# A low half of the weights made before, not after, the convolution in VectorE's queue

### Which function is being tuned?

```
h = rmsnorm(x, g_mix)
proj = h @ w_in
y = b + sum(xx[:, k:k + L] * w[k] for k in range(4))        # causal_dwconv
xbc_c = silu(causal_dwconv(xbc))                            # SSD: x, B, C
cb = einsum('bcqgn,bcsgn->bcgqs', Cc, Bc)                   # needs B and C after SiLU
u = causal_dwconv(lru_in)                                   # RG-LRU
...
```

### Which lines change?

On VectorE, `small(g, 4)` to `small(g, 7)` and `small(g, 13)` move from behind one convolution to ahead of it. Each still waits for its own high half (`w_large`). The last group has no number 13. Nothing else is changed; the work and the semaphores are the same.

```
+                small(g, 4)
                 conv(g, 1, C_SW, 32, 2 * g + 1)
-                small(g, 4)
+                small(g, 5)
                 conv(g, 2, C_SW, 32, g + 16)
-                small(g, 5)
+                small(g, 6)
                 conv(g, 3, C_SW, 32, g + 24)
-                small(g, 6)
+                small(g, 7)
                 conv(g, 4, C_LW, 8, g)
-                small(g, 7)
                 tokens(0)
...
                 if not last:
+                    small(g, 13)
                     conv(g, 0, C_SW, 32, 2 * g + 2, n=1)
-                    small(g, 13)
                 dve.wait_ge(gelu_ready.sem, gelu_ready.at(g, 1))
```

### What did one profiled run look like?

The page is one execution under the profiler, slowest core; times in us unless marked ns, Lnnn a source line. Parts: engine busy times, 40 slices in busy tenths (PEclk is TensorE's granted clock), DMA queues, the critical chain, the costliest instruction groups (busy, mean ns, idle before and its releaser), DMA issues.

```text
span 932.7 us, 16529 instructions
## 1 busy us (share of the span) xinstructions
PE 857.1 (92%) x5345; PEld 652.3 (70%) x5345; DVE 550.7 (59%) x1037; ACT 459.2 (49%) x782; POOL 176.1 (19%) x228
## 2 busy tenths in 40 slices
PE   6679999999989999999959999889999999999996
PEld 4478989888979888888759997674434343434474
DVE  2676878787787878788764542464333242433544
ACT  2476786877778787878773321362111111111243
POOL 0033434252424325252300000142000000000000
PEclk9869999999999999999869999989999999999998
DMA  8137382827356372837275504956999999999501
GB/s 217 46 79 186 78 227 70 229 78 216 105 140 164 85 219 71 227 83 222 67 195 172 160 21 137 383 194 247 388 394 394 392 395 392 397 392 396 176 1 51
DMA packets 208602, 188.53 MB, mean 202 GB/s; under 512 B 8000, under 2 KB 166392, under 8 KB 208568
## 3 DMA queue, kind: packets, MB, share of 16 engines
q1 hardware_dynamic: 206116, 186.53, 62.0%
q10 hardware_dynamic: 2452, 1.57, 0.6%
HBM read 176.88 MB, written 11.21 MB: 202 GB/s over the span
## 4 chain that ended last, share of the span: by engine, by line
PE 72%; DVE 13%; ACT 6%; issue 6%; DMA 1%; DVEq 1%; ACTq 0%; SPq 0%
PE bank L1810 12%; PE bank L1506 6%; PE bank L1841 6%; PE bank L1507 6%; PE bank L1508 6%; PE bank L1673 5%; PE bank L1773 4%; PE bank L1702 3%; PE bank L1861 3%; PE bank L1579 3%; PE bank L1677 3%; PE bank L1767 2%; PE bank L1573 2%; DVE cv L1119 1%; DVE arena L1236 1%
## 5 line engine op out<-in xcount | busy, mean ns | idle before, releaser
L1506 PE MATMUL bank<-h_hi,whi 128*128 128x288 f32 x640 | 200.4, 313 | 13.7 <-DVE wlo L1054 13.6
L1507 PE MATMUL bank<-h_lo,whi 128*128 128x288 f32 x640 | 193.0, 302 | 0.0
L1508 PE MATMUL bank<-h_hi,wlo 128*128 128x288 f32 x640 | 192.4, 301 | 0.0
L1506 PEld LDWEIGHTS bank<-h_hi,whi 128*128 128x128 f32 x640 | 124.4, 194 | 23.5 <-DVE wlo L1054 17.4
L1401 DVE TENSOR_TENSOR xT<-xT,bank 128x288 f32<-128x288 f32 x128 | 49.5, 449 | 147.1 <-PE bank L1773 146.9
L1507 PEld LDWEIGHTS bank<-h_lo,whi 128*128 128x128 f32 x640 | 124.8, 195 | 0.8
L1054 DVE TENSOR_TENSOR wlo<-wb,whi 128x1024 fp32r<-128x1024 f32 x82 | 108.4, 1323 | 28.4 <-ACT whi L738 21.2
L1508 PEld LDWEIGHTS bank<-h_hi,wlo 128*128 128x128 f32 x640 | 124.5, 194 | 0.0
L738 ACT ACTIVATE whi<-wb 128x1024 fp32r<-128x1024 f32 x82 | 86.9, 1061 | 28.5 <-PE bank L1508 16.1
L981 ACT ACTIVATE Gs<-bank 128x512 f32<-128x512 f32 x16 | 9.6, 597 | 139.2 <-PE bank L1810 139.2
L1841 PE MATMUL bank<-wb,a_T 128*64 128x512 f32 x256 | 58.5, 598 | 4.7 <-DVE a_T L1410 4.7
(11 more groups left out here) (382 smaller groups left out, 1620.4 us busy)
## 6 DMA issues: line engine op xcount, KB each, us to landing
wb<-in_w SPq DMA_DIRECT2D x80, 1024.0 KB, 12.6
wb<-in_w_in SPq DMA_DIRECT2D x80, 512.0 KB, 4.0
wb3a<-in_w SPq DMA_DIRECT2D x16, 1024.0 KB, 12.6
arena<-in_state_ssd SPq DMA_DIRECT2D x16, 512.0 KB, 6.0
out_new_ssd_s<-arena SPq DMA_DIRECT2D x16, 512.0 KB, 5.7
wb<-in_w_br_ssd SPq DMA_DIRECT2D x16, 512.0 KB, 3.8
wb<-in_w_br_lru SPq DMA_DIRECT2D x8, 512.0 KB, 3.8
wb<-in_w_out SPq DMA_DIRECT2D x8, 512.0 KB, 4.2
```

The costliest lines, as they stand in the source:

```text
L1506: mm(bP[i % 2][:, 0:T], hi, h_hi[:, k, :], start=(k == 0), stop=False)
L1507: mm(bP[i % 2][:, 0:T], hi, h_lo[:, k, :], start=False, stop=False)
L1508: ins = mm(bP[i % 2][:, 0:T], lo, h_hi[:, k, :], start=False, stop=(k == KC - 1))
```

### How long did it take before?

| what | value |
| --- | --- |
| profiled execution | 934.49 us |
| span in the trace | 932.7 us |
| TensorE matmul busy | 857.1 us (92%) |
| VectorE busy | 550.7 us (59%) |
| ScalarE busy | 459.2 us (49%) |
| GpSimd busy | 176.1 us (19%) |
| chain that ended last | PE 72%, DVE 13%, ACT 6%, issue 6%, DMA 1% |
| mean granted TensorE clock | 0.957 |

### Did it help?

The kernel now needs 6.5% more time.

The kernel after takes 995.56 us (median; 994.87 to 995.62), against 933.93 us before: a ratio of 1.0648, 95% interval 1.0632 to 1.0663, 61.6 us slower.

What follows compares the result with a forecast made beforehand. The prediction took TensorE to set the mixer's pace, with three engines near balance. The closed loop adds 8 x 4.4 = 35 us, giving 969, and the clock 16 us more: 985 us, range 964 to 998.

Steps and rivals of the forecast that it cites:

- both mechanisms: Mixer: a closed loop between ScalarE and VectorE, 35 us; TensorE's clock falling after the new idle stretch, 16 us more.
- the 51 us that the sum added: Mixer, eight groups: 8 x 4.4 = 35 us for the later SiLU 3, giving 969, then 16 us for the clock, giving 985.
- The turn of the loop: ScalarE and VectorE in the mixer: SiLU to high half 0.92, high half 1.06, low half 1.14, convolution 1.91, together 5.0 us.
- SiLU 3 of each group 4.4 us later: Mixer: low half 13 ahead (1.14) and three turns of 5.03 start SiLU 3 at 281.5, not 277.04; 35 us in eight groups.
- The clock was to cost 2 us for each fall: TensorE behind the idle stretch before C·B: half speed costs 2 us of full-speed work per fall, 16 us if in most groups.
- most of the 13.6 us: TensorE in the mixer: its 14 waits for low halves, 13.6 us in all, would mostly vanish.
- The way to the other side: Mixer: the loop's extra time hides behind TensorE's work, only the 13.6 us of waits vanish: 920 us; chance of faster 0.04.

### Why the prediction came true in its direction and size, and where its sum was off

The main cause: a low half of the weights ahead of the convolution closes a loop between two in-order queues. ScalarE makes high half i+3 behind SiLU i-1; SiLU i-1 needs convolution i-1; and VectorE now makes convolution i wait for the low half of i+3. One turn takes 5.11 us in the trace after, with both engines idle in turn, and three turns take 15.33 us in a middle group where 11.80 were taken before. TensorE, which needs the last SiLU of a group for the product of B and C, waits there for 33.2 us in all, before for 1.0. Opening the loop on ScalarE alone, with high halves 4 to 6 ahead of the SiLUs and VectorE's order left as changed, brought the kernel from 995.6 to 957.9 us. The second part is TensorE's clock: the loop leaves it idle for 3.8 to 4.3 us before the product of B and C, in or just behind this stretch the granted clock falls from 1.00 to 0.50 (2.4 to 1.2 GHz), and work behind it runs at half speed. With nothing changed but 28 unused matmuls in that idle stretch the kernel took 976.0 us, 19.5 less than the changed kernel, and the time from SiLU 3 to the squares for the group norm was 279.1 us in sum, before 279.3 and after the change 298.4.

Point by point:

- Forecast 985 us, range 964 to 998, slower; measured 995.56. The direction and both mechanisms held; the 51 us that the sum added were 61.6 in fact.
- The turn of the loop was put at 5.0 us. It is 5.11 (304.03 to 309.14). This step held.
- The loop was to bring SiLU 3 of each group 4.4 us later, 35 us in eight groups. In fact it is 40.8 us: 31.3 between SiLU 0 and SiLU 3, 8.3 between the squares and SiLU 0, 1.2 at the start. So this term was too small. The forecast took one middle group, in which SiLU 0 to SiLU 3 takes 11.80 us before; the second and the last group take 10.5 and 10.7, so the loop costs more in them, and the way from the squares to SiLU 0 of the second group grew by 2.6 us and not by 1.1.
- The clock was to cost 2 us for each fall, 16 us in all. The falls came in all eight groups and cost 19.2 us, 2.4 each; in the middle group shown, the way from the product of B and C to the next product that needs u grew by 3.4 us (8.44 against 5.01). The term was too small because it was the loss within one row of 4 us, while the clock stays down longer: in the group shown from 312 to about 323 us, partly in idle time.
- The change was to remove most of the 13.6 us in which TensorE waits for low halves. This step failed. The waits rose to 21.0 us; 1.7 of the rise lie in the prologue (one wait of 3.1 us where there was 1.4), the rest in the groups. Projection 3 no longer waits, but TensorE is then ready for projection 4 before low half 4 is made (0.4 us), and low half 5 hangs in the loop, so that projection 5, which did not wait before, waits 1.7 us. With low half 13 moved alone the saved wait was also only pushed on: about 2.2 us before projection 4 in place of 1.1 before each of projections 3 and 4, and the kernel took 938.3 us against 934.4.
- The way to the other side, that the loop's extra time hides behind TensorE's work and 920 us result, had no room: TensorE waits for SiLU 3 in each of the eight groups, for 4.26 us in the group shown.

Behind the wait for SiLU, matmuls of 288 columns start 0.24 us apart in the group shown, where at full clock they start 0.133 us apart (by the starts of every third, 318.88 to 319.60 and 326.21 to 326.61). The Trainium skill, "TensorE: Matmul & The Clock Gate", section "HAM oscillation — how this bites in real kernels", tells of a kernel whose TensorE waits once per tile, is throttled in the wait and starts every tile cold. The trace agrees in the main, once per group and with a wait for SiLU in place of a transfer: in five of the eight groups the product of B and C starts at half clock, in three the fall comes just behind it.

VectorE stood for 2.05 us in front of low half 5, with convolution 2 right behind it, whose first tap had been ready since 302.25: the engine did not take the one for the other. That the queues of ScalarE and VectorE are strict FIFO is what the Trainium skill states in "PSUM — Partial Sum Buffer", section "Engine vs sequencer instructions", and the trace agrees.

What stays open: the 10 us by which the kernel with the loop opened and the idle stretch filled (944.6 us) stays above the kernel before. Nearly all of them lie ahead of SiLU 3. ScalarE's new order may cost them, or the low halves ahead in some way besides the loop; neither was tried by itself.

### What carries over to other kernels?

Before an operation is moved ahead of another in an in-order queue, follow its wait back: if what it waits for stands, on the other engine, behind something that needs the operation now pushed back, the move closes a loop and turns two overlapped engines into two that take turns. Add up one turn from the rows and compare it with the pace of the engine that should set the time; here 5.0 us, by the rows of the kernel before, against 3.2 us for the 24 matmuls of a projection that start 0.133 us apart was visible before a line was changed. And price the new idle stretch on TensorE twice: once for its length, and once for the half-speed work behind it.

### What was not expected of the hardware?

- Filling an idle stretch with matmuls that nobody reads made the kernel faster by 19.5 us, as the granted clock then stayed at 1.00 behind that stretch.
- With high halves 4 to 6 ahead of the SiLUs (957.9 us), TensorE is idle for only 1.7 to 2.5 us before the product of B and C, and the clock still fell behind it in six of the eight groups. The length alone does not decide: in the two groups below the stretch is the same within 0.05 us, and the clock fell in only one (TensorE's row and the 4 us that follow, in each).

```profile
184.56 0.89 PE L1597 MATMUL bank<-xbc 128*128 128x128 f32 x6 [2.41 <-ACT xbc L799]
...
237.44 0.91 PE L1597 MATMUL bank<-xbc 128*128 128x128 f32 x6 [2.46 <-ACT xbc L799]
```
```profile
184.00:188.00 4.00, 3.44 (x23) 2.88 (x24) 2.17 (x3) 3.76 (x7) 0.00 (x0) 1.00 1.16 336
...
238.00:242.00 4.00, 4.00 (x17) 3.10 (x16) 2.96 (x5) 3.94 (x6) 0.00 (x0) 0.52 1.14 313
```

- The kernel before has falls of its own, at the ends of five groups. At 204 to 208 us, for one, the granted clock was 0.57, with TensorE recorded busy for all 4 us and for 3.49 of the 4 us ahead of them.

```profile
200.00:204.00 4.00, 3.49 (x28) 3.17 (x27) 3.27 (x11) 2.22 (x5) 2.46 (x6) 1.00 0.46 131
204.00:208.00 4.00, 4.00 (x18) 3.80 (x18) 3.69 (x5) 3.77 (x5) 2.17 (x3) 0.57 0.00 0
```
